# Hybrid decoder layer: four PSUM banks instead of two for the late merge groups beside the attention, and longer slots behind the last step

**Trace summary.** One profiled execution on the slowest core, in us unless ns is written; L12 is line 12 of the kernel. 1 busy time (PEld: TensorE's weight loads), 2 busy tenths in 40 slices (PEclk: granted clock), 3 DMA queues, 4 the chain that ended last, 5 costly groups with the idle time before them and its releaser, 6 DMA issues.

```text
span 796.8 us, 15342 instructions; the slowest of 8 cores (788.9 to 796.8 us)
## 1 busy us (share of the span) xinstructions
PE 749.3 (94%) x4804; PEld 384.1 (48%) x4804; DVE 478.4 (60%) x789; ACT 377.2 (47%) x901; POOL 94.5 (12%) x193
## 2 busy tenths in 40 slices
PE   1689999999999999999999999998999999999998
PEld 1444454454444444356555666664444444444443
DVE  1456576987978878756887676676422333223343
ACT  3566545458988988955655554454111111111000
POOL 2312236010101001100000111112111111100000
PEclk9999999999999999999999999999999999999999
DMA  8846661192627526680233444456633339500973
GB/s 202 202 135 134 134 98 33 21 148 54 105 65 113 96 57 107 109 111 10 53 52 50 74 81 74 74 81 88 113 54 54 53 61 209 94 8 28 331 288 145
DMA packets 72623, 79.66 MB, mean 100 GB/s; under 512 B 47648, under 2 KB 48288, under 8 KB 71904
## 3 DMA queue, kind: packets, MB, share of 16 engines
q0 software_dynamic: 17968, 35.32, 28.9%
q1 hardware_dynamic: 54576, 43.37, 20.9%
HBM read 93.78 MB, written 13.51 MB: 135 GB/s over the span
## 4 chain that ended last, share of the span: by engine, by line
PE 79%; DMA 6%; DVE 5%; ACT 4%; issue 4%; POOL 0%; SPq 0%; DVEq 0%; ACTq 0%; POOLq 0%
PE p_pair L676 26%; PE p_pair L536 24%; PE p_pair L553 10%; PE p_pair L693 7%; PE p_pair L596 6%; DMA s_oT<-s_onb 4%; DMA s_xbuf<-xin 2%; PE p_pair L577 2%; PE p_pair L637 1%; PE p_pair L626 1%; ACT s_qb L811 1%; PE p_pair L513 1%; DVE s_xnb L864 1%; ACT s_PT L832 0%; DVE s_PT L888 0%
## 5 line engine op out<-in xcount | busy, mean ns | idle before, releaser
L536 PE MATMUL p_pair<-s_xnT,s_ring 128*128 128x512 bf16 (+2 forms) x1280 | 255.1, 352 | 8.1 <-DVE s_gbuf L917 3.2
L536 PEld LDWEIGHTS p_pair<-s_xnT,s_ring 128*128 128x128 bf16 x1280 | 117.0, 100 | 129.3 <-issue 14.7
L676 PE MATMUL p_pair<-s_xnT,s_ring 128*128 128x512 bf16 x512 | 122.4, 383 | 3.2 <-DVE s_sgb L1008 3.2
L553 PE MATMUL p_pair<-s_wqkv,s_xnT 128*128 128x512 bf16 x416 | 98.1, 379 | 0.0
L832 ACT ACTIVATE s_PT<-p_pair 128x1024 bf16<-128x1024 f32 x66 | 67.6, 1024 | 42.7 <-PE p_pair L577 40.9
L676 PEld LDWEIGHTS p_pair<-s_xnT,s_ring 128*128 128x128 bf16 x512 | 50.0, 98 | 61.3 <-issue 5.3
L1209 POOL DMA_DIRECT2D s_ring<-w_g x64 | 33.9, 539 | 327.7 <-PE p_pair L637 129.9
L596 PE MATMUL p_pair<-s_xnT,s_wza 128*128 128x256 bf16 (+1 forms) x576 | 70.7, 268 | 1.1 <-DVE s_za L994 1.1
L811 ACT ACTIVATE s_qb<-s_qr,s_rq 128x64 bf16<-128x64 f32 x272 | 68.6, 335 | 0.3 <-ACT s_rq L803 0.3
L553 PEld LDWEIGHTS p_pair<-s_wqkv,s_xnT 128*128 128x128 bf16 x416 | 40.4, 98 | 47.2
L1008 DVE SCALAR_TENSOR_TENSOR s_sgb<-s_sgb,p_pair 128x512 f32<-128x512 f32 x32 | 21.9, 686 | 67.9 <-PE p_pair L676 67.9
(11 more groups left out here) (111 smaller groups left out, 888.7 us busy)
## 6 DMA issues: line engine op xcount, KB each, us to landing
s_ring<-w_g POOLq DMA_DIRECT2D x64, 256.0 KB, 5.4
s_xbuf<-xin SPq DMA_DIRECT2D x18, 512.0 KB, 6.7
s_xo<-xin SPq DMA_DIRECT2D x17, 512.0 KB, 8.1
y<-s_xo SPq DMA_DIRECT2D x34, 256.0 KB, 3.8
s_ring<-w_b POOLq DMA_DIRECT2D x32, 256.0 KB, 6.2
s_wqkv<-w_qkv POOLq DMA_DIRECT2D x6, 512.0 KB, 9.0
s_wza<-w_za POOLq DMA_DIRECT2D x8, 256.0 KB, 7.2
s_wo<-w_o POOLq DMA_DIRECT2D x2, 1024.0 KB, 13.9
```

Of the source, the lines that this page charges most:

```text
L536: ins = e.matmul(o, lhsT=ring[ch % RING][:, kk, :], rhs=xnT[:, kk, c0:c0 + width], start=(kk == 0), stop=(kk == 7))
L553: ins = e.matmul(bank(Q_BANK[t % 4]), lhsT=xnT[:, k, ucol(u)], rhs=wqkv[w % 2][:, k, :], start=(k == 0), stop=(k == 7))
L676: ins = e.matmul(merge_bank(*ev), lhsT=ring[ch % RING][:, k, :], rhs=(xnT, qT, xnT, obT)[ty][:, k, c0:c0 + 512], start=(k == 0), stop=(k = ...
```

**Old kernel.**

| what | value |
|---|---|
| time, median of 3 | 799.63 us |
| lowest and highest | 795.59 and 886.15 us |
| span of the profiled execution, slowest core | 796.8 us |
| spans of the 8 cores | 788.9 to 796.8 us |
| PE busy | 749.3 us (94%) |
| DVE, ACT, POOL busy | 478.4, 377.2, 94.5 us |
| chain that ended last: PE / DMA / DVE / ACT / issue | 79% / 6% / 5% / 4% / 4% |
| PE waits at merge groups (L676) | 3.2 us for DVE L1008, once; 0.7 us for DVE L1001, once |

**Task.**

```python
xn = _rms_norm(h, norm_w)
p = jnp.einsum('ntd,de->nte', xn, w_in)
q, k, v, z_a, b, c, hc, z_b, g_a, g_b = jnp.split(p, _split_points(), axis=-1)
...
o_a = attend(q, k, v, sinks)              # 128-query blocks, window 128
...
o_b = b * _causal_conv(u_ext, conv_w)
br_a = jnp.einsum('nte,ed->ntd', o_a * jax.nn.silu(z_a), w_proj_a)
br_b = jnp.einsum('nte,ed->ntd', o_b * jax.nn.silu(z_b), w_proj_b)
mixed = jax.nn.sigmoid(g_a) * br_a + jax.nn.sigmoid(g_b) * br_b
return h + jnp.einsum('ntd,de->nte', mixed, w_out), k, v, u_ext
```

**Modification.** Merge groups that come before the last gate tile's second part (there are G_WIDE of them) keep the two banks. Those after it, up to the end of the shared stretch, rotate over banks 4, 7 and the two old ones. The first of them waits for VectorE to have read gate tile 32 out of bank 4, the second for tile 33 out of bank 7, the next two for the merge group that last held their bank, and every later one for the group four before it instead of two before it. In the four slots behind the last step, 2.5 merge groups per slot are planned instead of 1.6, so that more of them come before the stretch in which merge groups rotate over all banks.

```diff
-CONV_END, M_RATE = 11, 1.6
+CONV_END, M_RATE, END_RATE = 11, 1.6, 2.5
...
     for i in range(-LEAD, NS + 4):
-        room += conv_rate if i <= CONV_END else M_RATE
+        room += conv_rate if i <= CONV_END else M_RATE if i < NS else END_RATE
...
+    G_WIDE = len([ev for ev in plan[:plan.index(("FB", NF - 1 - LEAD))] if ev[0] in ("M", "M4")])
...
             if ev in shared:
-                return bank((6, 5)[shared.index(ev) % 2])
+                g = shared.index(ev)
+                if g < G_WIDE:
+                    return bank((6, 5)[g % 2])
+                return bank((4, 7, (6, 5)[G_WIDE % 2], (6, 5)[(G_WIDE + 1) % 2])[(g - G_WIDE) % 4])
             return bank(2 * ev[2] + ev[1] % 2)
...
+            def wait_merge_bank(g):
+
+                n = g - G_WIDE
+                if n in (0, 1):
+                    e.wait_ge(s_zg, NF - 1 + n)
+                elif n >= 4:
+                    e.wait_ge(*consumed(*shared[g - 4]))
+                elif g >= 2:
+                    e.wait_ge(*consumed(*shared[g - 2 if n < 0 else G_WIDE - 4 + n]))
+                else:
+                    e.wait_ge((s_g, s_y3)[g], NB)
...
                 elif ev[0] == "M4":
                     j = ev[1]
-                    g = shared.index(ev)
-                    e.wait_ge(*consumed(*shared[g - 2]))
+                    wait_merge_bank(shared.index(ev))
...
                     if ev in shared:
-                        g = shared.index(ev)
-                        if g >= 2:
-                            e.wait_ge(*consumed(*shared[g - 2]))
-                        else:
-                            e.wait_ge((s_g, s_y3)[g], NB)
+                        wait_merge_bank(shared.index(ev))
```

**Predicted.** The prediction took TensorE, busy 94% of the span, to bound the kernel. A gain of 5.5 us and a price of 5.5 us summed to about zero, perhaps 1 us won: 797 us, range 791 to 803.

**Effect.** The kernel needs nearly the same time, 0.37% more.

| | before | after |
|---|---|---|
| time, median of 12 runs | 796.89 us | 799.56 us |
| lowest | 794.4 us | 797.65 us |
| ratio after/before | | 1.0037, 95% interval 1.0024 to 1.0050 |
| spans of the 8 cores, profiled execution | 788.9 to 796.8 us | 792.6 to 798.9 us |

The kernel became 0.37% slower, some 3 us. The change is clear of the noise, and it goes the other way than forecast.

A forecast was written before the change was run, and what follows sets the result against it.

The forecast's parts named there:

- TensorE's idle time in the last attention slots is what counts: Whole kernel: TensorE is busy 94% of the span with unchanged work, so only its idle time there can be won.
- The new waits, 0.6 and 3.9 us: First two merge groups after the last gate tile: waits for VectorE to read tiles 32 and 33, about 0.6 and 3.9 us.
- The slow matmuls behind the stall, at most 1.5 us: After the second merge group's 3.9 us stall: slow matmuls, adding 1.5 us less some slack.
- +5 to +6: Last attention steps: the new waits and slow matmuls push back scores, PV and normalized outputs, +5 to +6 us.
- The gain of 5.5 us from the waits between 550 and 570 us: Last attention slots: four banks and longer slots win back 5.0 us idle plus 1.5 us slow matmuls, less about 1 us.
- 1 us to stay: Between 550 and 570 us: about 1 us of PV's waits for masked scores was expected to remain.

**Why the prediction was wrong.**

It forecast about zero, perhaps 1 us won, and the kernel became some 3 us slower (ratio 1.0037, 1.0024 to 1.0050). The time of 799.56 us is within the forecast range of 791 to 803, which was wide enough for a gain or a loss of several us, so that says little; the direction was missed.

**Main cause of the outcome.** The first two merge groups behind the last gate tile were given the banks of the last two gate tiles. TensorE is ready for the second group some 3 us after it finishes gate tile 33 (at 541.9, the tile at 538.9), but VectorE reads that tile only in the next slot of the plan, behind the mask of the scores, until 545.7. TensorE stood idle for 3.89 us, plus 0.62 us at the first group, and the clock was at its lower level (1.2 GHz) for part of the time after: the granted clock averaged 0.70 from 540 to 550 us, and the next group took 3.57 us instead of 1.89. With only these two waits added to the kernel before (two banks, short slots), it took 802.47 us against 797.09 (ratio 1.0072). With the same change but the order of the four banks turned round, the two old banks first and the two gate banks last, the waits vanish and the kernel took 792.61 us (ratio 0.9950). Bank order alone is therefore worth 0.9% (1.0037 / 0.9950 = 1.0087, some 7 us).

**That TensorE's idle time in the last attention slots is what counts: right.** Between the last gate tile and the output projection the work is the same. In that stretch, the kernel with no stall took 191.3 us, before it was 194.5 (median of the cores), after 197.8, and with the waits alone 201.5. The measured times follow in the same order.

**The new waits, 0.6 and 3.9 us: right in place and size.** They measured 0.62 and 3.89 us. They were read ahead from one subtraction: when VectorE reads the tile in the trace before, minus when TensorE starts the group that gets the bank.

**The slow matmuls behind the stall, at most 1.5 us: too small.** On the slowest core the slow pieces cost (3.57 - 1.89) + (2.33 - 1.90) + (0.60 - 0.39) = 2.3 us. The stall has no slack behind it on the typical core either: the two waits alone lengthened the stretch by 7.0 us there, where +5 to +6 was forecast for the waits and the slow matmuls together. In device time they cost 5.4 us (802.47 against 797.09), within the forecast: the two long cores of the kernel before, with their wait of over 3 us for a merge bank, have no counterpart in the kernel with the waits.

**The gain of 5.5 us from the waits between 550 and 570 us: the step that failed.** It was 5.0 us of idle time and 1.5 us of slow matmuls, less 1 us to stay, all read from the slowest core (core 3) only. There VectorE waited 2.6 us for a transpose, TensorE's wait for one of the two merge banks to be consumed (the two-bank wait) grew to 3.21 us, and the next group ran slow. Only one other core was like it. On the other six the two-bank wait was 0.98 to 1.98 us with no slow group behind it, and the stretch took 194.2 to 195.2 us instead of 198.2. Against the 191.3 us without these waits, only 2.9 to 3.9 us were to be had on these six cores. Won back beside the two new waits were about 2.8 us of device time (ratio 1.0072 with the waits alone, 1.0037 with the whole change), or 3.7 us of the stretch on the median core (201.5 to 197.8). Since the new stall hit all eight cores (3.89 to 4.27 us), the spans moved together: those of the profiled executions rose from 788.9 to 796.8 us to 792.6 to 798.9 us. On cores like the one the forecast was read from, the sum was near zero as forecast (198.2 before, 197.5 to 198.8 after). On the typical core, it was +3.3 us. The profiled execution of the kernel before was also a long one: in 15 others the slowest core took 793.8 to 797.3 us, median 795.2, against its 796.8; in the 12 of the kernel after it took 796.5 to 800.4 us, median 798.5, which is 3.3 us more as well.

**The two parts of the change.** The longer slots alone helped (795.52 us, ratio 0.9976): they put one more group ahead of the last step's PV (the weighted sum of the values), whose wait of 1.1 us vanished. The four banks alone made it slower (800.52 us, ratio 1.0049). The forecast had booked both as a gain less the price of the stall, which is the right account with wrong sizes. In the stretch, by medians of the cores: 194.5 us before, +7.0 for the two waits, -1.7 for the four banks behind them, -2.0 for the longer slots, 197.8 us after.

The Trainium skill, page "TensorE: Matmul & The Clock Gate", section "Why this matters for your kernels", advises against longer gaps between bursts of matmuls in which TensorE idles, as such a gap puts it back to the reduced clock. The traces agree for the stall of 3.89 us, with the granted clock of 0.70 beside it.

**What to carry to other kernels.**

When a buffer is handed from one use to another, compare the time its last reader ends with the time the new writer would start, and give the buffers that come free last to the groups that come last: here the same four banks cost or gained time by their order alone. A stall read from the slowest core can be that core's own; look at the same stretch on every core before booking it as a gain. When a change has two parts, such as more buffers and another pacing, time them apart, since here one hid in the loss of the other.

**What was unexpected of the hardware.**

The clock did not fall after every idle time of the same length. In the kernel before with only the longer slots, an idle time of 1.99 us on core 5 was followed by a slow group:

```profile
554.48 3.21 PE L676 MATMUL p_pair<-s_xnT,s_ring 128*128 128x512 bf16 x8 [1.99 <-DVE s_sgb L1008]
```

In the kernel before, one of 1.98 us on core 0 was not:

```profile
550.41 1.89 PE L676 MATMUL p_pair<-s_xnT,s_ring 128*128 128x512 bf16 x8 [1.98 <-DVE s_sgb L1008]
```

What tells the two apart was not tried. It makes the price of one idle time uncertain by 1.3 us (3.21 - 1.89).

The transposing DMA, a fixed part of the attention, landed at very different times beside the same loads: in the kernel before, VectorE's longest wait for it in the last slots was 2.6 us on core 3 and 0.2 us on core 7 of one execution. Whether the ring's weight loads, which run at the same time, cause this was not tested.
